# Window attention of a hybrid encoder layer: value products of two query heads in one group of matmuls

### What does this kernel compute?

```python
def windowed_gqa(q, k, v, sink):          # 16 query heads share 4 key/value heads
    ...
    def one_block(args):
        ...
        sc = jnp.einsum('bqhgd,bkhd->bhgqk', qi, ki, preferred_element_type=jnp.float32) * scale
        sc = jnp.where(valid, sc, -jnp.inf)
        m = jnp.maximum(jnp.max(sc, axis=-1), sink_f)
        p = jnp.exp(sc - m[..., None])
        denom = jnp.sum(p, axis=-1) + jnp.exp(sink_f - m)
        p = p / denom[..., None]
        o = jnp.einsum('bhgqk,bkhd->bqhgd', p, vi.astype(jnp.float32))
        return o.astype(q.dtype)
...
mix = jnp.concatenate([attn_out, ssm_out, mem_out], axis=-1)
x = x + mix @ w_out
```

### What was edited?

Two units of the same pair of key/value heads and the same tile, in blocks b and b + 1, now follow one another (`pair_of`), and their values are computed together: one group of 6 matmuls whose moving operand is both places of `pt`, 2 x 87 = 174 columns, with the value tokens loaded once for both. The group stands in every second tick: tick 2k + 5 takes units 2k and 2k + 1, ahead of that tick's transposes, where unit i's group stood in tick i + 5 before. The copies of turned weights wait for the group that read their place, the output of a group is copied in two halves, and there is one tick fewer. All functions that map a unit to its block and tile use the new order.

```diff
--- before.py
+++ after.py
@@ -80,7 +80,7 @@
 TURNS, VALUES = 3, 5
 PAIRS = HQ
 TICK0 = Q + 6
-LAST = TICK0 + PAIRS + VALUES
+LAST = TICK0 + PAIRS + VALUES - 1
 BY_SIDE = dict(zip((2, 3, 4, 5, 8, 11, 14, 17), range(O1, O2)))
 SPLIT = MK
 HIGHS, HALVES_AHEAD = 6, 3
@@ -141,6 +141,11 @@
     def freed(self, engine, name):
         by, count = self.uses[self.by_name[name]]
         engine.wait_ge(self.S["freed_" + by], count)
+
+
+def pair_of(i):
+
+    return 2 * (i // 4) + i % 2, i // 2 % 2
 
 
 def head_units():
@@ -674,7 +679,7 @@
 
 
                 def scores(i):
-                    b, t = i // 2, i % 2
+                    b, t = pair_of(i)
                     pe.wait_ge(S["turned"], len(TURNED) - 8 + b + 1)
                     outs = [banks.open(pe, ("s", i, r), "mask") for r in range(2)]
                     for r in range(2):
@@ -691,14 +696,15 @@
                         m.then_inc(S["filled"], 1)
 
                 def values(i):
-                    b, t = i // 2, i % 2
-                    banks.freed(pe, ("pt", i, 0))
-                    banks.freed(pe, ("pt", i, 1))
+                    b, t = pair_of(2 * i)
+                    for first in (2 * i, 2 * i + 1):
+                        banks.freed(pe, ("pt", first, 0))
+                        banks.freed(pe, ("pt", first, 1))
                     ps = banks.open(pe, ("o", i), "score")
                     for j in range(KPARTS):
                         for r in range(2):
                             g = 2 * (b // 4) + r
-                            m = T.matmul(ps[r * DH:(r + 1) * DH, 0:TW], v_tok[:, t, j, g * DH:(g + 1) * DH], pt[:, i % 2, r, j * TW:(j + 1) * TW],
+                            m = T.matmul(ps[r * DH:(r + 1) * DH, 0:2 * TW], v_tok[:, t, j, g * DH:(g + 1) * DH], pt[:, :, r, j * TW:(j + 1) * TW],
                                          start=(j == 0), stop=(j == KPARTS - 1))
                     m.then_inc(S["filled"], 1)
 
@@ -776,8 +782,8 @@
                         ones_product("y_ms", W, [y_sq[:, b] for b in range(4)])
                         memory_output(0)
                         memory_output(1)
-                    if i >= VALUES:
-                        values(i - VALUES)
+                    if i >= VALUES and (i - VALUES) % 2 == 0:
+                        values((i - VALUES) // 2)
                     if 0 <= i - TURNS < PAIRS:
                         weights_turn(i - TURNS)
 
@@ -787,7 +793,7 @@
                     return T.matmul(square_sums[:, 0:W], mats[:, ONES], x1_sq[:, m_], start=(m_ == 0), stop=(m_ == KC - 1))
 
                 for c in range(O2, UP):
-                    whole_product(c, place_whole, (lambda k: banks.freed(pe, ("o", 2 * k + 1))) if c == O2 else None)
+                    whole_product(c, place_whole, (lambda k: banks.freed(pe, ("o", 2 * (k // 2) + 1))) if c == O2 else None)
                     if c == O2 + 2:
                         square_sums = banks.open(pe, "x1_ms", "act")
                         square_sum(0).then_inc(S["filled"], 1)
@@ -1018,7 +1024,7 @@
                 def weights_copy(i):
                     ps = banks.take(act, ("pt", i, 0))
                     if i >= 2:
-                        act.wait_ge(S["filled"], banks.number(("o", i - 2)))
+                        act.wait_ge(S["filled"], banks.number(("o", i // 2 - 1)))
                     A.activation(pt[:, i % 2, 0], ps[0:KPART, 0:KPARTS * TW], ACT.Copy
                                  ).then_inc(banks.free(("pt", i, 0)), 1)
 
@@ -1489,7 +1495,7 @@
                     s = i % SM
                     dve.wait_ge(S["e"], 2 * i + 2)
                     if i >= RECS:
-                        dve.wait_ge(S["filled"], banks.number(("o", i - RECS)))
+                        dve.wait_ge(S["scaled_act"], i - RECS + 1)
                     v.reciprocal(rec[:, i % RECS], row_sum[:, s]).then_inc(S["rec"], 1)
                     dve.wait_ge(S["rec"], i + 1)
                     v.tensor_scalar(sm[:, s, 1, 1:], sm[:, s, 1, 1:], rec[:, i % RECS, 1:2], None, ALU.mult).then_inc(S["scaled_dve"], 1)
@@ -1497,13 +1503,14 @@
                 def weights_copy(i):
                     ps = banks.take(dve, ("pt", i, 1))
                     if i >= 2:
-                        dve.wait_ge(S["filled"], banks.number(("o", i - 2)))
+                        dve.wait_ge(S["filled"], banks.number(("o", i // 2 - 1)))
                     v.tensor_copy(pt[:, i % 2, 1], ps[0:KPART, 0:KPARTS * TW]).then_inc(banks.free(("pt", i, 1)), 1)
 
                 def output(i):
-                    b, t = i // 2, i % 2
+                    b, t = pair_of(2 * i)
                     ps = banks.take(dve, ("o", i))
-                    v.tensor_copy(place_whole(b)[:, t * TW:(t + 1) * TW], ps[:, 0:TW]).then_inc(banks.free(("o", i)), 1)
+                    v.tensor_copy(place_whole(b)[:, t * TW:(t + 1) * TW], ps[:, 0:TW]).then_inc(S["o_first"], 1)
+                    v.tensor_copy(place_whole(b + 1)[:, t * TW:(t + 1) * TW], ps[:, TW:2 * TW]).then_inc(banks.free(("o", i)), 1)
 
                 def residual(c):
 
@@ -1582,8 +1589,8 @@
                         heads(c)
                     if Q + 3 <= c <= Q + 4:
                         memory_turned(c - Q - 3)
-                    if i >= VALUES:
-                        output(i - VALUES)
+                    if i >= VALUES and (i - VALUES) % 2 == 0:
+                        output((i - VALUES) // 2)
                     if 0 <= i - TURNS < PAIRS:
                         weights_copy(i - TURNS)
 
@@ -1774,7 +1781,7 @@
                         pool.dma_start(m_raw[:, k], ap["mem"][:, k + MS]).then_inc(S[f"m_loaded{k}"], 16)
 
                 def sink_column(i):
-                    b, s = i // 2, i % SM
+                    (b, t), s = pair_of(i), i % SM
                     if i >= SM:
                         pool.wait_ge(S["filled"], banks.number(("pt", i - SM, 1)))
                         pool.wait_ge(S["rec"], i - SM + 1)
@@ -1839,7 +1846,7 @@
                 for c in range(O2, NCHUNK):
                     if c == O2:
 
-                        banks.freed(pool, ("o", PAIRS - 1))
+                        banks.freed(pool, ("o", PAIRS // 2 - 1))
                         pool.dma_start(valid[:, :], ap["valid"]).then_inc(S["valid"], 16)
                     if c == UP + 1:
```

### What does the profiler show before the change?

How to read it: one execution, slowest core, us unless ns; L and a number is a source line. 1 busy time by engine, 2 the same in 40 slices (tenths; PEclk the granted TensorE clock), 3 DMA queues, 4 the chain that set the end, 5 groups by cost and what they waited for, 6 DMA issues and landing times.

```text
span 457.4 us, 8677 instructions; the slowest of 8 cores (456.0 to 457.4 us)
## 1 busy us (share of the span) xinstructions
PE 445.9 (97%) x3161; PEld 416.1 (91%) x3161; DVE 317.2 (69%) x724; ACT 240.5 (53%) x525; POOL 74.9 (16%) x121
## 2 busy tenths in 40 slices
PE   4899999999999999999999999999999999999997
PEld 3777999999998889989988777999999999999997
DVE  1876889588665886847687875117777777789671
ACT  3855236425522665953375774226566656596430
POOL 0207066022615100241211000000000000000110
PEclk9999999999999999999999999999999999999999
DMA  7945110113855436672243212566777786868820
GB/s 206 321 163 168 38 43 15 47 47 90 253 188 197 151 107 187 202 222 92 93 140 114 73 48 94 156 211 198 224 227 235 234 233 227 239 225 248 258 83 23
DMA packets 20169, 72.26 MB, mean 158 GB/s; under 512 B 2572, under 2 KB 2972, under 8 KB 20000
## 3 DMA queue, kind: packets, MB, share of 16 engines
q1 hardware_dynamic: 18576, 66.61, 46.3%
q0 software_dynamic: 1552, 5.10, 4.3%
HBM read 70.99 MB, written 0.72 MB: 157 GB/s over the span
## 4 chain that ended last, share of the span: by engine, by line
PE 95%; DMA 2%; DVE 1%; ACT 0%; SPq 0%; issue 0%
PE banks L417 36%; PE banks L432 13%; PE banks L400 7%; PE banks L401 6%; PE banks L402 6%; PE banks L433 6%; PE banks L682 3%; DMA xs<-in_x 2%; PE banks L573 2%; PE banks L701 2%; PE banks L690 2%; PE banks L556 1%; PE banks L449 1%; PE banks L460 1%; PE banks L484 1%; PE banks L671 1%
## 5 line engine op out<-in xcount | busy, mean ns | idle before, releaser
L417 PE MATMUL banks<-acts_f,w_all 128*128 128x174 f32 (+1 forms) x1040 | 172.4, 320 | 0.0
L417 PEld LDWEIGHTS banks<-acts_f,w_all 128*128 128x128 f32 x1040 | 159.9, 190 | 5.6 <-issue 2.2
L432 PE MATMUL banks<-acts,high_of 128*128 128x344 f32 (+1 forms) x328 | 92.0, 357 | 0.0
L400 PE MATMUL banks<-acts,w_hi 128*128 128x346 f32 (+3 forms) x192 | 63.7, 332 | 1.6 <-DVE acts L1162 1.6
L401 PE MATMUL banks<-acts,w_hi 128*128 128x346 f32 (+3 forms) x192 | 62.1, 323 | 0.0
L402 PE MATMUL banks<-acts,w_lo 128*128 128x346 f32 (+3 forms) x192 | 62.0, 323 | 0.0
L432 PEld LDWEIGHTS banks<-acts,high_of 128*128 128x128 f32 x328 | 61.7, 188 | 0.0
L433 PE MATMUL banks<-acts,w_lo 128*128 128x174 f32 (+1 forms) x240 | 58.3, 243 | 0.0
L1103 ACT ACTIVATE high_of<-w_all 128x1024 fp32r<-128x1024 f32 x41 | 42.6, 1048 | 11.4 <-PE banks L433 11.4
L433 PEld LDWEIGHTS banks<-acts,w_lo 128*128 128x128 f32 x240 | 45.8, 191 | 0.0
L1631 DVE TENSOR_TENSOR w_lo<-w_all,high_of 128x1024 fp32r<-128x1024 f32 x30 | 36.7, 1224 | 10.0 <-ACT high_of L1103 10.0
(11 more groups left out here) (236 smaller groups left out, 715.2 us busy)
## 6 DMA issues: line engine op xcount, KB each, us to landing
w_all<-in_weights SPq DMA_DIRECT2D x118, 512.0 KB, 4.5
xs<-in_x SPq DMA_DIRECT2D x8, 518.0 KB, 12.4
rows<-scratch_rows POOLq DMA_DIRECT2D x1, 1392.0 KB, 10.1
m_raw<-in_mem POOLq DMA_DIRECT2D x8, 128.0 KB, 4.9
x<-in_x POOLq DMA_DIRECT2D x1, 696.0 KB, 7.1
out<-y_out POOLq DMA_DIRECT2D x7, 86.0 KB, 3.5
rope<-in_rope POOLq DMA_DIRECT2D x1, 430.0 KB, 4.2
mats<-in_mats SPq DMA_DIRECT2D x1, 256.0 KB, 12.9
```

What stands on the lines that cost most here:

```text
L400: T.matmul(o, w_hi[:, c % RING, j], h, start=first, stop=False)
L417: return T.matmul(o, w_all[:, slot(c), j * P:(j + 1) * P], moving, start=first, stop=final)
L432: T.matmul(ps[:, 0:2 * width], high_half(c)[:, j], both, start=first, stop=False)
```

### How long did it take before?

| | before |
|---|---|
| time, median of 3 runs | 477.77 us (459.35, 477.77, 478.9) |
| profiled execution, its own time | 459.16 us |
| its span, slowest core (core 3) | 457.4 us |
| spans of the eight cores | 456.0 to 457.4 us |
| granted TensorE clock | 0.999 to 1.000 |
| busy over the span: PE, DVE, ACT, POOL | 445.9 us (97%), 317.2 us (69%), 240.5 us (53%), 74.9 us (16%) |
| chain that ended last: PE | 95% |
| PE's value products (L701) | 192 instructions, first start 249.6, last 285.3 us |
| PE's transposes of weights (L690) | 96 instructions, first start 241.1, last 284.1 us |
| busy in 260 to 264 us: PE, DVE, ACT | 4.00, 3.75, 3.21 of 4.00 us |
| busy in 264 to 268 us: PE, DVE, ACT | 4.00, 2.27, 2.47 of 4.00 us |

### What happened to the run time?

The kernel needs nearly the same time, 0.34% more.

| | before | after |
|---|---|---|
| time, median of 8 runs | 459.39 us | 460.89 us |
| ratio after / before | | 1.0034, 95% interval 1.0024 to 1.0044 |
| span, slowest core of the profiled execution | 457.4 us | 458.7 us |
| spans of the eight cores | 456.0 to 457.4 us | 457.8 to 458.7 us |
| busy PE, of all instructions | 445.9 us | 444.1 us |

The change made the kernel 1.5 us slower: little, but clear of the interval, where "no difference to speak of" was forecast. (The 477.77 us ahead of the prediction is the median of three runs that stand at two levels; over eight runs the median is 459.39 us.)

A forecast was written before the change was run, and what follows sets the result against it. TensorE was taken to set the pace at about 249 to 286 us; 459.2 us less 1.6 us saved on value products plus 1.9 us of exposed waits gave about 459.5 us, range 457.5 to 479.5 us.

The forecast's parts named there:

- The gain: TensorE's value products, about 249 to 286 us: halves overlap at 174 columns, saving 1.0 to 2.1 us, say 1.6 us.
- the size of the waits: TensorE's value products reading transposes copied one tick earlier: exposed waits in ticks 7, 13 and the last give back 1.9 us.
- inner wait: Ticks 7 and 13: value products wait for VectorE's copy of the transposes, 0.7 us exposed in each.
- the last wait: Last tick: copy ends at 284.79 us, transposes began at 283.65 us and take 0.6 us; 0.5 us exposed.
- Hidden behind a weight product: Ticks where a weight product stands between the transposes' copy and the value products: the wait costs nothing.
- The rival: the halves don't overlap, 467 us: Value products: 1.92 us in place of 1.22 us, eight times 0.7 us; some 467 us with waits; no separate chance given.

### Why was the prediction wrong?

**The main cause.** The wide groups save some 1.7 us, and TensorE's waits for the copies of turned weights cost 3.2 us. In the trace of the changed kernel it starts its value group 1.16 us late twice (in ticks 7 and 13; a tick is one step of the attention's loop) and 0.92 us late at the end. What the merging saves: eight groups of 1.04 us in place of sixteen of 0.61 us are 8 x (1.22 - 1.04) = 1.4 us, and some 0.3 us more lie around them, as twelve transposes in a row take about 1.05 us in place of 2 x 0.60 us, and a weight product followed at once by transposes 2.47 us (256.08 to 258.55 us) in place of 2.56 us. One more wait, that of the transposes in tick 16 for ScalarE's scaling, grew from 0.27 to 0.40 us. That is 3.4 us lost and 1.7 us saved, against the measured 1.61 us by which the stage from the first scores to the remaining output products became longer; the kernel took 460.89 us in place of 459.39 us. Three kernels show the cause. With the same wide groups one tick later and two more places for the turned weights the kernel took 458.28 us against 459.22 us before. With the wide groups where the change put them and only VectorE's list reordered in two ticks, it took 458.93 us. With no wide group, and the narrow ones one tick earlier, it took 464.29 us.

**The gain: right.** The prediction said that the two 64-channel halves overlap at 174 columns as well, that a wide group would cost 0.96 to 1.09 us, and that all of them would save 1.6 us. A group took 1.04 us, 87 ns for each of its twelve instructions, where the full-width product of the same 174 columns has 160 ns for each, so the pairs do run together. By the Trainium skill, "TensorE: Matmul & The Clock Gate", "Part 3: Packing small matmuls — row/col tiling", matmuls with fewer than 128 output partitions can run at the same time in different parts of the array; the trace agrees, as both instructions of a pair start at 282.30 us. The lower bound of 0.96 us was six times the average of a long product, which leaves out the ends of a group: the pairs of this one start at 282.30, 282.50, 282.65, 282.80, 282.95 and 283.10 us and what follows it at 283.34 us, so that a pair takes 0.15 us in the middle and more at both ends.

**The step that failed: the size of the waits.** The prediction named all three waits and their cause, put them at 0.7, 0.7 and 0.5 us, 1.9 us in all, and with the 1.6 us saved came to +0.3 us. They are 1.16, 1.16 and 0.92 us, 3.2 us. The 1.3 us between are the whole distance from the forecast +0.3 us to the stage's +1.6 us (the 0.1 us more that the merging saved and the 0.13 us more of tick 16 cancel). The range of 457.5 to 479.5 us held the measured 460.89 us, but is so wide that this says nothing for the forecast of no difference. What was missing from them:

- It had the rows for a longer inner wait. In the kernel before, VectorE's copy ends 0.36 us after the next value group has begun (270.67 against 270.31 us), and a tick without a value group brings TensorE there 0.61 us sooner: 0.97 us. To come to 0.7 us the copies would have to end 0.3 us sooner. They did not, for VectorE waits for the scores before it begins the mask, 0.99 us after their start in both kernels (267.60 to 268.59 us before, 250.44 to 251.43 us after); its copy ended 2.92 us after the start of the scores in place of 3.07 us. The estimate also looked at VectorE's copy alone. A group needs both heads, and ScalarE's copy ends last, at 253.48 us against 253.36 us, because its scaling waits for VectorE's reciprocal, which stands behind the mask of a later unit. Counted from the start of the scores it ends after 3.04 us in both kernels (270.64 and 253.48 us), as these rows of the kernel before show:

```profile
267.60 0.82 PE L682 MATMUL banks<-k_all,acts_f 64*87 64x348 f32 x4
...
268.59 0.58 DVE L1483 CUSTOM_DVE_ANT_0 acts_f<-banks,acts_f 87x348 f32<-87x348 f32 x1 [0.21 <-PE banks L682]
...
270.28 0.36 ACT L1022 ACTIVATE acts_f<-banks 116x261 f32<-116x261 f32 x1
```

- From the end of the copy to the first matmul that waits for it pass 0.21 us more (253.48 to 253.69 us) in the inner waits and 0.26 us (285.05 to 285.31 us) in the last one. The sum had no term for this.
- For the last wait the prediction's rows gave 0.54 us. To this come the 0.26 us and one thing more: two units' transposes now follow each other directly, and VectorE does its residual add (284.39 us) between the two copies. Its second copy begins 0.42 us after the last transpose has started (284.22 and 284.63 us), where the first one began 0.28 us after (283.77 and 284.04 us): 0.14 us.

So the inner wait could have been had from the trace of the kernel before: 3.04 us to the end of ScalarE's copy, less the 2.10 us in which TensorE gets from the scores to its group (scores, transposes and scores again: 0.75, 0.60 and 0.75 us), is 0.94 us, and 0.21 us more is 1.15 us.

**Hidden behind a weight product: right.** No value group in a tick with a product, or in the tick after one, waits for a copy (in tick 9 the chain of waits has the scores at 259.16 us for 0.75 us and the group at 259.92 us). The waits stand where the last product lies two ticks back.

**The rival: the halves don't overlap, 467 us.** It did not happen. The order of units, which the prediction left out of the sum, costs nothing: alone in the kernel before it gave a ratio of 1.0003 (0.9993 to 1.0013).

**The distance costs without any wide group, too.** The kernel before, with its narrow groups one tick earlier and nothing else changed, took 464.29 us against 459.22 us. So reading the copy one tick after its transposes costs by itself, without the 174 columns: narrow groups waited 0.48 us in the ticks where no product covers the copy. The merged group waits longer there, 1.16 us, above all because the tick ahead of it has lost its own value group of 0.61 us, which had covered part of the wait. Of the 5.1 us the waits explain 3.8 us; the rest is the clock of the slowest core, told at the end.

### What carries over to other kernels?

Merging every two small matmul groups into one also takes the later member's slack away: count how many ticks lie between the last producer and the merged consumer, and give the buffer one more pair of places if it is fewer than before. To size such a wait, follow every producer to its last start in the trace, with the in-order work that stands ahead of it on its engine (here the mask of a unit that isn't needed yet), add the time from a copy's end to the first matmul that waits for it (0.21 to 0.26 us here), and take the start of that work from a row relative to what it waits for, and not from when the engine was last busy. Where no buffer is to be had, the same time may lie in the order of one engine's list in the few ticks where nothing covers the wait.

### What did the runs show of the hardware that was not expected?

With the narrow groups one tick earlier, TensorE's granted clock fell to about half, 1.2 in place of 2.4 GHz, on one core right behind three short waits (1.2 us at 279.6 us, then 0.6 us at 285.6 us and 0.6 us at 287.4 us). It fell as the last value group began, at about 288.2 us, stayed there while the first full-size products ran, and came back at about 291.6 us. That core took 462.2 us where the others took 459.8 to 460.9 us. The seven other cores had the same waits and kept the full clock. In each of the four runs of that kernel between one and four cores, not the same ones, show a mean clock of 0.996 in place of 0.999 to 1.000, and the slowest core was such a core each time (462.2 to 462.6 us). In the changed kernel, with waits of 1.16 us at 252.5 us and 0.92 us at 284.4 us, no core of the six runs of 460.5 to 461.2 us is under 0.999, and in the kernel before no core of the 22 runs of 458.8 to 459.5 us is under 0.998. So the lower clock goes with the many short waits of that one kernel, on some of eight cores only, and cost 1.6 us on top of them on the core traced; whether they caused it, and what decides which core, no run here shows.
